# New order of the first tiles, of the turn between passes and of the layer ends in a hybrid decoder trunk

### Which function is being tuned?

```python
def trunk(x, p, s_hgrn, ...):
    h = x
    for i in range(DEPTH):                      # 4
        j = i // 2
        hn = rmsnorm(h, norm_mix[i])
        if i % 2 == 0:
            y, S = hgrn2_mixer(hn, s_hgrn[j], w_in_a[j], lbs[j], gnorm_a[j], w_out_a[j])
        else:
            y, vt = chunk_mlp_mixer(hn, w_in_b[j], ln_v_g[j], ln_v_b[j], w_spatial[j], b_spatial[j], w_out_b[j])
        h = h + y
        gate = jax.nn.sigmoid(rmsnorm(h, norm_ple[i]) @ w_ple_gate[i])
        h = h + gate * (p[i] @ w_ple_proj[i])
    return rmsnorm(h, norm_final), ...

def chunk_mlp_mixer(h, w_in, ln_g, ln_b, w_sp, b_sp, w_out):
    u, v, z = jnp.split(h @ w_in, 3, axis=-1)
    u = jax.nn.gelu(u)
    v = layernorm(jax.nn.gelu(v), ln_g, ln_b)
    ...
    s = jnp.einsum('gts,bnsgd->bntgd', w, vc) + b_sp.T[None, None, :, :, None]
    y = (u * s * jax.nn.silu(z)) @ w_out
```

### What was edited?

- The start: the first activation tile and the gain row are loaded before the sample activations; the loads of tiles 2 to 7 wait for an earlier tile to land; `nsq` runs two tiles ahead, `tr` follows its `nhn` directly, and the first `q_parts` come earlier.
- Layer ends and the turn: `nsq` of tile 7 comes before `tr` of tile 6, the products wait in new places between the norms, and the rest of `q_parts` of the next layer's first head moves from `mixer_a` to the end of `boundary`. At the turn the tiles 6 and 7 of the next pass are normed with products between them.
- `out` of an odd layer waits, per K tile, for that K tile of `gT`, where it waited for the last one before its first matmul; the last `sp` stages are in a new order.
- The zeroing of the moment sums (`bz`) always stands in tile 4 of the layer end; the tail copies of v (`cv`) come at k = 2 to 5; two weight loads of pass 1 come later; the first load of sample states waits in the queue of SyncE for the last tile of pass 1.

```diff
@@ -32,25 +32,31 @@
 
 def order():
 
+    first = ("m", 0, 0)
+    yield "x", (0, 0)
+    yield "gb", first
+    for lt in range(1, 8):
+        yield "x", (0, lt)
     yield "xs", ()
-    yield "gb", ("m", 0, 0)
-    for lt in range(8):
-        yield "x", (0, lt)
     yield "w", (("wv", 0, 0, 0), 0)
     yield "w", (("wq", 0, 0, 0), 7)
+    for lt in range(2):
+        yield "nsq", first + (lt,)
     for lt in range(8):
-        yield "nsq", ("m", 0, 0, lt)
-        yield "nhn", ("m", 0, 0, lt)
-        if lt == 0:
+        yield "nhn", first + (lt,)
+        yield "tr", first + (lt,)
+        if lt < 6:
+            yield "nsq", first + (lt + 2,)
+        if 1 <= lt < 5:
+            yield from both(("vz", (0, 0, 0, lt - 1)))
+        if lt == 3:
             yield "w", (("wq", 0, 0, 1), 6)
-            yield "w", (("wv", 0, 0, 1), 5)
-        if lt > 0:
-            yield "tr", ("m", 0, 0, lt - 1)
-            if lt < 5:
-                yield from both(("vz", (0, 0, 0, lt - 1)))
         if lt == 5:
             yield from q_parts((0, 0, 0), 0)[0:2]
-    yield "tr", ("m", 0, 0, 7)
+            yield "w", (("wv", 0, 0, 1), 5)
+        if lt == 6:
+            yield from q_parts((0, 0, 0), 0)[2:4]
+    yield from q_parts((0, 0, 0), 0)[4:6]
     for p in range(2):
         for i in range(4):
             if i % 2 == 0:
@@ -95,7 +101,7 @@
         yield "w", (("wq",) + n + (0,), 7)
     for s in range(8):
         yield "out", (i, p, s, 0)
-        if s == (4 if p == 1 else 0) and b_next:
+        if s == 4 and b_next:
             yield "bz", n
         if s == 7:
             if b_next:
@@ -135,8 +141,9 @@
             yield "nsq", again + (s - 3,)
             yield "nhn", again + (s - 3,)
     if b_next:
-        yield "w", (("wbv",) + n + (2,), 0 if p == 1 else 1)
-        yield "w", (("wbv",) + n + (3,), 2 if p == 1 else 3)
+        if p == 0:
+            yield "w", (("wbv",) + n + (2,), 1)
+            yield "w", (("wbv",) + n + (3,), 3)
         yield "bld", n
         first = [[("bv", n + (0, lt))] for lt in range(6)]
     elif a_next:
@@ -154,30 +161,47 @@
         yield "nsq", again + (5,)
         yield "nhn", again + (5,)
     yield "ple", (i, p, 7)
+    yield "nsq", kind + (7,)
+    if turn:
+        yield "nhn", kind + (7,)
+        yield "x", (1, 7)
     if b_next:
+        if p == 1:
+            yield "w", (("wbv",) + n + (2,), 0)
+            yield "w", (("wbv",) + n + (3,), 2)
         yield "w", (("wuz",) + n + (0,), 4)
         yield "w", (("wuz",) + n + (1,), 5)
+    if turn:
+        yield "tr", again + (5,)
+    elif kind[0] != "f":
+        yield "tr", kind + (6,)
+    yield from sum(first[2:4], [])
+    if turn:
+        yield "nsq", again + (6,)
+        yield "nhn", again + (6,)
+        yield from sum(first[4:6], [])
+        yield "tr", again + (6,)
+        yield from q_parts(n + (0,), 0)[2:6]
+        yield "nsq", again + (7,)
+        yield "nhn", again + (7,)
+        yield "tr", again + (7,)
+    elif a_next:
+        yield from sum(first[4:6], [])
+        yield "nhn", kind + (7,)
+        yield from q_parts(n + (0,), 0)[2:4]
+        yield "tr", kind + (7,)
+        yield from q_parts(n + (0,), 0)[4:6]
+    elif b_next:
+        yield "nhn", kind + (7,)
+        yield from sum(first[4:6], [])
+        yield "tr", kind + (7,)
+    else:
+        yield "nhn", kind + (7,)
     if a_next:
         yield "w", (("wq",) + n + (1,), 6)
         yield "w", (("wv",) + n + (1,), 5)
         if n[1] == 1:
             yield "stl", n
-    if turn:
-        yield "tr", again + (5,)
-    elif kind[0] != "f":
-        yield "tr", kind + (6,)
-    yield from sum(first[2:4], [])
-    yield "nsq", kind + (7,)
-    yield from sum(first[4:6], [])
-    yield "nhn", kind + (7,)
-    if turn:
-        yield "x", (1, 7)
-        for lt in (6, 7):
-            yield "nsq", again + (lt,)
-            yield "nhn", again + (lt,)
-            yield "tr", again + (lt,)
-    elif kind[0] != "f":
-        yield "tr", kind + (7,)
 
 
 def both(st):
@@ -247,7 +271,7 @@
 
     c0 = (i, p, 0)
     qa, qb = q_parts(c0, 0), q_parts(c0, 1)
-    yield from [qa[2], qb[0], qa[3], qb[1], qa[4], qa[5]]
+    yield from qb[0:2]
     if p == 1:
         yield "sb", c0
         yield "q2", c0
@@ -298,8 +322,8 @@
     for k in range(2, 16):
         for st in together(uz(k), {0: sp(k - 2)[0:1], 1: sp(k - 2)[1:]}):
             yield st
-        if p == 1 and k in (2, 4, 6, 7):
-            yield "cv", (i, p, (2, 4, 6, 7).index(k))
+        if p == 1 and 2 <= k <= 5:
+            yield "cv", (i, p, k - 2)
         if k % 2 == 1 and k < 13:
             yield "w", (("wuz", i, p, (k + 3) // 2), 4 + ((k + 3) // 2) % 2)
         if k == 4:
@@ -315,8 +339,9 @@
             yield "w", (("wg", i, p, 0), 4)
         if k == 15:
             yield "w", (("wg", i, p, 1), 5)
-    yield from sp(14)
+    yield "sp", (i, p, 14, 0)
     yield "sp", (i, p, 15, 0)
+    yield from sp(14)[1:]
 
 
 def ntile(p):
@@ -900,10 +925,10 @@
             def out(i, p, lt, e):
                 if i % 2 == 0:
                     pe.wait_ge(*free(("tp", i, p, 7, lt // 4)))
-                else:
-                    pe.wait_ge(s_gs, SP["sp", i, p, 15, lt // 4])
                 pp = bank(("out", i, p, lt, e))
                 for a in range(16):
+                    if i % 2 == 1:
+                        pe.wait_ge(s_gs, SP["sp", i, p, a, lt // 4])
                     key = ("wo", i, p, a // 8, e)
                     w = wview(key, 512)
                     w_ready(key)
@@ -1750,6 +1775,8 @@
             def x(p, lt):
                 if p == 1:
                     sp.wait_ge(s_yn, YN["f", 4, 0, lt])
+                elif lt >= 2:
+                    sp.wait_ge(d_x[lt // 4], 16)
                 nc.sync.dma_start(out=hx[:, lt, :], in_=xin[8 * p + lt, :, :]).then_inc(d_x[lt], 16)
 
             def gb(*a):
@@ -1793,6 +1820,8 @@
                 before_this = ((i - 1) % 4, p if i else 0)
                 for b, a in ((1, 0), (0, 1)):
                     sp.wait_ge(s_r, w_last(("wo",) + before_this + (a, b)))
+                if i == 0:
+                    sp.wait_ge(d_x[7], 32)
                 n = PART[i, p, 0, 0]
                 part_load(n)
                 part_load(n + 1)
```

### What does the profiler show before the change?

How to read it: one execution, slowest core, us unless ns; L and a number is a source line. 1 busy time by engine, 2 the same in 40 slices (tenths; PEclk the granted TensorE clock), 3 DMA queues, 4 the chain that set the end, 5 groups by cost and what they waited for, 6 DMA issues and landing times.

```text
span 2901.2 us, 49097 instructions; the slowest of 8 cores (2864.1 to 2901.2 us)
## 1 busy us (share of the span) xinstructions
PE 2646.0 (91%) x15334; PEld 1304.6 (45%) x15616; DVE 1747.3 (60%) x2784; ACT 1347.3 (46%) x3159; POOL 648.2 (22%) x881
## 2 busy tenths in 40 slices
PE   4999799989899899988899999988989999989888
PEld 2445344444455444444344444444544444534444
DVE  3567344754777345755688844477458886446754
ACT  3556356324566355325455534622345554364223
POOL 1333210001343210012344422000124443200001
PEclk8789999999999999999899999998999999999999
DMA  5484433731374351734587743265047886054721
GB/s 116 72 125 79 75 58 59 128 70 28 72 135 79 75 94 29 143 84 138 130 196 197 192 130 67 50 133 110 1 99 187 196 204 209 1 102 85 123 58 45
DMA packets 61707, 302.93 MB, mean 104 GB/s; under 512 B 7056, under 2 KB 13456, under 8 KB 37520
## 3 DMA queue, kind: packets, MB, share of 16 engines
q0 software_dynamic: 31552, 188.79, 37.2%
q1 hardware_dynamic: 29904, 110.98, 10.9%
HBM read 427.38 MB, written 61.15 MB: 168 GB/s over the span
## 4 chain that ended last, share of the span: by engine, by line
PE 73%; DVE 10%; issue 6%; DMA 6%; ACT 4%; POOL 2%; DVEq 0%; SPq 0%; ACTq 0%; POOLq 0%
PE pR L807 13%; PE pR L910 12%; PE pR L996 12%; PE pR L984 8%; PE pR L779 8%; PE pR L934 7%; DMA w<-WG 2%; PE pTr L761 2%; PE pP L948 2%; PE pP L839 1%; DMA w<-WBV 1%; PE pR L897 1%; DVE C L1327 1%; DVE htok L1272 1%; PE pP L827 1%
## 5 line engine op out<-in xcount | busy, mean ns | idle before, releaser
L807 PE MATMUL pR<-w,hn 128*128 128x512 bf16 (+1 forms) x2096 | 526.1, 395 | 20.3 <-ACT hn L1050 7.7
L910 PE MATMUL pR<-w,gT 128*128 128x512 bf16 x1984 | 473.3, 389 | 27.2 <-DVE gT L1587 18.2
L996 PE MATMUL pR<-hn,w 128*128 128x512 bf16 x1994 | 459.5, 382 | 19.1 <-DVE C L1561 15.0
L1045 ACT ACTIVATE junk<-hx 128x1024 bf16<-128x1024 f32 x144 | 152.0, 1056 | 430.9 <-DVE hx L1459 272.0
L807 PEld LDWEIGHTS pR<-w,hn 128*128 128x128 bf16 (+1 forms) x2176 | 207.4, 100 | 267.7 <-issue 96.5
L1272 DVE SCALAR_TENSOR_TENSOR htok<-hx,rsn,C 128x1024 bf16<-128x1024 f32 x120 | 154.1, 1284 | 275.9 <-POOL rsn L1671 272.4
L910 PEld LDWEIGHTS pR<-w,gT 128*128 128x128 bf16 x2048 | 201.5, 100 | 263.6 <-issue 49.9
L996 PEld LDWEIGHTS pR<-hn,w 128*128 128x128 bf16 x2048 | 194.7, 98 | 237.2 <-issue 26.7
L779 PE MATMUL pR<-hn,w 128*128 128x512 bf16 x991 | 251.9, 402 | 9.9 <-ACT hn L1050 5.8
L934 PE MATMUL pR<-w,hn 128*128 128x512 bf16 x1001 | 235.1, 387 | 16.1 <-DMA w<-WG 13.3
L984 PE MATMUL pR<-w,hn 128*128 128x512 bf16 (+1 forms) x1062 | 243.7, 387 | 6.6 <-DMA w<-WBV 4.9
(11 more groups left out here) (202 smaller groups left out, 4193.5 us busy)
## 6 DMA issues: line engine op xcount, KB each, us to landing
w<-WAVZ POOLq DMA_DIRECT2D x32, 1024.0 KB, 11.8
w<-WBUZ POOLq DMA_DIRECT2D x32, 1024.0 KB, 10.3
w<-st_in SPq DMA_DIRECT2D x28, 1024.0 KB, 9.3
ss_out<-w SPq DMA_DIRECT2D x28, 1024.0 KB, 6.3
w<-WO POOLq DMA_DIRECT2D x24, 1024.0 KB, 14.7
w<-WAQF POOLq DMA_DIRECT2D x32, 512.0 KB, 6.2
w<-WBV POOLq DMA_DIRECT2D x16, 1024.0 KB, 14.5
snb<-st_in POOLq DMA_DIRECT2D x32, 512.0 KB, 7.9
```

What stands on the lines that cost most here:

```text
L807: ins = mm(pp[0:M, :], lhsT=hn[:, kt, lt * 128:lt * 128 + M], rhs=w[:, kt, :], start=(kt == 0), stop=(kt == 7))
L910: ins = mm(pp[:, :], lhsT=gT[:, a, 128 * lt:128 * lt + 128], rhs=w[:, a % 8, :], start=(a == 0), stop=(a == 15))
L996: ins = mm(pp[:, :], lhsT=w[:, kt, off:off + 128], rhs=hn[:, kt, 512 * b:512 * b + 512], start=(kt == 0), stop=(kt == 7))
L1045: fn(out=junk[:, :], in_=hx[:, lt, :], func=AF.Square, scale=1.0 / 32.0, accum_out=ssn[:, n % 16:n % 16 + 1]).then_inc(s_sq, 1)
```

### How fast was the old version?

| what | value |
|---|---|
| median of three runs | 3044.13 us |
| lowest and highest run | 2880.2 and 3227.24 us |
| the profiled execution | 2902.29 us |
| span of its slowest core, number 2 | 2901.2 us |
| spans of its eight cores | 2864.1 to 2901.2 us |
| TensorE busy (matmuls) | 2646.0 us, 91% |
| VectorE, ScalarE, GpSimd busy | 1747.3, 1347.3 and 648.2 us |
| mean granted TensorE clock, core 2 | 0.953 |
| DMA | 302.93 MB, mean 104 GB/s |

### Did it help?

The kernel now needs 1.7% less time.

| what | before | after |
|---|---|---|
| ratio of the times, 95% interval | | 0.9833 [0.9802, 0.9865] |
| times the ratio rests on | 2880.2, 2885.23 us | 2831.56, 2835.26, 2837.21 us |
| spans of the eight cores in the profile | 2864.1 to 2901.2 us | 2807.3 to 2836.2 us |
| granted TensorE clock of the cores | 0.953 to 0.966 | 0.968 to 0.975 |

The kernel became faster by 1.7%, about 48 us.

A forecast was written before the change was run, and what follows sets the result against it. TensorE was taken to bound the kernel. Gaps closed at the start (8 us), turn (12), odd mixers' ends (14) and other layer ends (12) made 46 us of 2880 to 2902; 42 were taken off, giving 2848 us, range 2815 to 2885.

The forecast's parts named there:

- That TensorE bounds the kernel and only gaps can be closed: Whole kernel: TensorE is busy in 2646.0 of 2901.2 us; no matmul is removed, so only gaps can close.
- Start, 8 us: First 62 us, TensorE idle for 37.6: norming two tiles ahead should return 8 us; the first weight's arrival stays.
- End of the odd mixers, 3.5 us for each of four: Odd mixers' ends: waiting per K tile lets 14 of 16 matmuls start early, 3.5 us each, 14 us for four.
- Layer ends without the turn, 2 us for each of six: Layer ends, idle 5.6 of 45 us: earlier square of tile 7 and query chain take perhaps 2 us each, 12 us.
- The turn, 12 us: At the turn, 18.2 of 60 us idle: products now stand between the steps from embedded tile to next norm, 12 us.
- What the prediction took off again, 4 us of 46: Whole kernel: some of the 46 us should return as waits for weights or banks further on, so 42 are taken off.
- the way to the slower side: Query chain ahead of the last norms, at four recurrence-layer starts, and late first loads eat the gain and 10 us more: 2900 us.

### Why was the prediction right in the amount and wrong in several of its terms?

The prediction was 2848 us, 42 us off, in a range of 2815 to 2885 us, with a chance of 0.71 for a change within 2%. The runs that the ratio rests on took 2831.56 to 2837.21 us, a ratio of 0.9833 [0.9802, 0.9865], about 48 us off and within 2%. The amount owes something to luck. The four places in its sum were to give 8, 12, 14 and 12 us, 46 in all; on the median core they gave 8.9 (start), 3.2 (turn), 17.6 (ends of the odd mixers) and 16.2 us (layer ends), 45.9 in all, with one term 9 us too large and two 4 us too small.

**The main cause.** TensorE stood idle at both ends of the odd layers, and the new order closes most of these gaps. Putting the old layer ends and the old turn back alone made the time 2860 to 2863 us, 26 us more than with the change (on the median core 17 us of it at the fronts of the odd layers and 3 at the turn); putting the old end of the odd mixers back alone made it 2855 to 2857 us, 20 us more. The start is worth up to 10 us more (2843 to 2849 us with the old start). These three make 56 us by the times and 37 us by the ratios to the kernel before timed beside them, against 48 measured: single parts can be told from the time of the slowest core only that well, and the stretches on the median core are the firmer figures.

**That TensorE bounds the kernel and only gaps can be closed: right.** No matmul went away.
**Start, 8 us: right on the median core,** 8.9 us, and 4 to 10 us in the time. With the square sums two tiles ahead, the three waits of the first products for a copied tile (7.8 us on core 0 before) are gone from the list.

**End of the odd mixers, 3.5 us for each of four: too small, and for half the reason.** The four ends gained 17.6 us on the median core. The wait per K tile, which the prediction named, gave 10.0; the other 8.4 (measured against 18.4 for both) came from the order of the last spatial stages, which it did not weigh. In the old order the half of K tile 15 that the first output product needs was queued behind the second half of K tile 14. The two were separated in one order only: the wait per K tile was taken out with the new order in place, not the other way round.

**Layer ends without the turn, 2 us for each of six: wrong in where.** The four in front of odd layers gave 3.3 to 4.7 us each, 16.2 in all, the two in front of recurrence layers nothing. The reason is ScalarE's queue: tile 7's square waited 3.1 us behind the evacuations of two products although its tile was ready (4.6 to 6.1 us in pass 1), and the old order put back brought 19 us more of waiting in front of the transposes (80.0 instead of 61.0 us). Before a recurrence layer the square came 1.5 us earlier as well, but the first transposed keys did not. The query chain on VectorE and GpSimd stands in that stretch in either order; that it is what holds the keys was not tested.

**The turn, 12 us: the step that failed most.** It gave 3.2 us to the second transposed keys of the first head, and 0.5 us to the first residual addition of that layer. The stretch was as idle after as before: TensorE was busy for 41.05 of 60 us, before 41.81. The prediction held that products between the steps would cover the chain from an embedded tile to the next norm. They did not: with the change TensorE still stood 7.8 us in front of the transposes of tile 7 (8.6 us in the longest such wait before). Part of that the change made itself, by putting the query chain ahead of the norm of tile 7. The root of that tile waited in GpSimd's queue for the query products until 1332.2 us, with its square done at 1329.5, and VectorE, with the keys of the chain ahead of it, began to scale the tile at 1333.6. With the norm ahead of the query chain the stretch is another 3.0 us shorter, so part of the missing gain lay in the order, and 34.5 us of chain remained all the same.

**The tail copies: not in the sum.** Before, VectorE waited for a store of the copied tail of v, 8.1 us on core 0. The earlier copies removed that wait, and 10.8 us from two layers on the median core. In the time this is worth nothing: with the old places alone the kernel took 2833 to 2838 us, as with the new ones. The cores that end last wait in its stead for the rows of gains, 12.2 us in one layer on the slowest core and 0.7 us on another.

**What the prediction took off again, 4 us of 46, and the way to the slower side.** It expected new waits for weights or banks. The wait of the last spatial products for a free PSUM tile, which it read as 12.6 us, was 21.9 us with the second tile's 9.3 us, and became 18.2 us; the new order alone pays 3.7 us there. The query chain, which was to slow the later norms at four starts of recurrence layers, did so at the turn (3.0 us), and in pass 0 the start of the second recurrence layer became longer: 237.8 us to its first residual addition, against 234.3 us with the old layer ends put back (and 236.4 us before). What the loads held back at the start cost was not separated: in the first 62 us ScalarE waited 8.2 us for tiles on core 2 after and 5.8 us on core 0 before, within a start that became 8.9 us shorter.

### What carries over to other kernels?

With queues that each run in order, look for a short step that is ready but stands behind long ones (here a square of 1 us behind two evacuations). To move it up takes no work from any engine, and the gap that it closes also shortens the time at the slow clock. Where a wait is for the last of many parts, ask both whether the wait can be split and whether the last part is made last for a reason; here each was worth about half. A gain on the median core counts only if the slowest core has it too: a store removed from the path there let a load take its place.

### What was not expected of the hardware?

Two cores of one die had a stretch at a lower clock that the others did not have, in one execution: in the kernel before, cores 2 and 3 were at a granted clock of 0.80 and 0.81 from 60 to 210 us, the other six at 0.96 to 0.97, and their first output product of layer 0 was added at 313.2 and 312.0 us, where the others did so at 287.7 to 290.8. This is why the two profiles differ by 65 us in their longest spans and the times by 48 only. Neither the profile with the old start nor any other one showed it again, and its cause stays open.

The same load of gain rows varied a lot from core to core in one execution: issued at the same place, it held VectorE up for 0.7 us on core 2 and 12.2 us on core 4 of the kernel after. The weight loads of core 4 were slower in that stretch too: in 60 us around it the loads of gains took 17.9 us to land (median of four) and those of the weights WBUZ and WO 14.8 and 21.7 us; on core 2 these took 10.2, 8.9 and 15.5 us, though core 4 moved less, 122 GB/s against 143. Why is open.
